# Sums over partitions in four 32-column strips of the array, joined by one ones-product

## What was changed

The array's 128 columns are used as four strips of 32, each writing 32 partitions of a PSUM bank. In a norm, tile 4 * turn + q goes to strip q with 32 columns of ones; ScalarE copies the 128 rows of strip sums into the first squares' place, and a product with the 128x128 ones joins them, after product 2 instead of before it. Every sum is then counted 32 times, which the root's scale takes back. Head, key and group squares go to strips without a join, since each strip's rows are sums of their own; the spreads that read the rows back take them from the strip's 32 partitions (all 128 for keys). Group squares of the first half of tokens move from steps 12 and 13 to step 13, and the second half's are taken two groups at a time.

```diff
         n_scaled, n_sq, n_ss, n_rt, n_r = [sem(f"norm_{n}") for n in ("scaled", "squared", "summed", "root", "rstd")]
+        n_parts, n_part_out = sem("norm_strip_sums"), sem("norm_strip_sums_taken")
+
+        def quarter(q):
+            return slice(32 * q, 32 * q + 32)
+
+        def row_strip(q, r):
+
+            return ident[quarter(q), 32 * q + r:32 * q + r + 1]
 
...
                     do(act.activation(self.squares[kt], halves(xT[:, kt]), ACT.Square), n_sq)
 
+            def take_strips(self, act, do):
+
+                act.wait_ge(n_parts, self.i + 1)
+                do(act.activation(self.squares[0], pair_ap(self.q), ACT.Copy), n_part_out)
+
             def root(self, act, do):
                 act.wait_ge(n_ss, self.roots + 1)
-                do(act.activation(halves(rstd), pair_ap(self.q), ACT.Sqrt, bias=eps, scale=1.0 / D), n_rt)
-
-            def pe(self, pe):
+                do(act.activation(halves(rstd), pair_ap(self.q), ACT.Sqrt, bias=eps, scale=1.0 / (32 * D)), n_rt)
+
+            def pe_strips(self, pe):
+
                 for h in range(2):
                     claim(pe, 2 * self.q + h, n_rt, self.roots + 1)
-                for kt in range(KT):
-                    pe.wait_ge(n_sq, self.tiles + kt + 1)
+                for turn in range(KT // 4):
+                    pe.wait_ge(n_sq, self.tiles + 4 * turn + 4)
                     for h in range(2):
-                        last = pe.matmul(ps[:, 2 * self.q + h, 0:HALF], ones,
-                                         self.squares[kt][:, h], start=kt == 0, stop=kt == KT - 1)
+                        for q in range(4):
+                            last = pe.matmul(ps[quarter(q), 2 * self.q + h, 0:HALF], ones[:, 0:32],
+                                             self.squares[4 * turn + q][:, h], start=turn == 0, stop=turn == KT // 4 - 1)
+                last.then_inc(n_parts, 1)
+
+            def pe(self, pe):
+
+                pe.wait_ge(n_part_out, self.i + 1)
+                for h in range(2):
+                    last = pe.matmul(ps[:, 2 * self.q + h, 0:HALF], ones, self.squares[0][:, h], start=True, stop=True)
                 last.then_inc(n_ss, 1)
...
                 for h in range(2):
                     claim(pe, 6 + h, hs_rt, 1)
-                for j in range(12):
-                    pe.wait_ge(hs_sq, j + 1)
+                for turn in range(3):
+                    pe.wait_ge(hs_sq, 4 * turn + 4)
                     for h in range(2):
-                        last = pe.matmul(ps[0:24, 6 + h, 0:HALF], window[:, 34 - 2 * j:58 - 2 * j],
-                                         nsq[:, j, h * HALF:(h + 1) * HALF], start=j == 0, stop=j == 11)
+                        for q in range(4):
+                            last = pe.matmul(ps[quarter(q), 6 + h, 0:HALF], window[:, 34 - 2 * turn:66 - 2 * turn],
+                                             nsq[:, 4 * turn + q, h * HALF:(h + 1) * HALF], start=turn == 0, stop=turn == 2)
                 last.then_inc(hs_ss, 1)
...
                     for a in range(2):
                         last = pe.matmul(ps[a * HD:(a + 1) * HD, 6 + h, 0:HALF],
-                                         ident[0:24, 2 * j + a:2 * j + a + 1].to_broadcast([24, HD]),
-                                         rq[0:24, h * HALF:(h + 1) * HALF], start=True, stop=True)
+                                         row_strip(j % 4, 2 * (j // 4) + a).to_broadcast([32, HD]),
+                                         rq[quarter(j % 4), h * HALF:(h + 1) * HALF], start=True, stop=True)
                 last.then_inc(hs_bc, 1)
...
-                        norm1.pe(pe)
+                        norm1.pe_strips(pe)
                         in_slot(pe, s)
                         pe.wait_ge(f_turns, TURNS_BEFORE["nsa_in"] + 3)
+                    if u == 0 and j == 3:
+                        norm1.pe(pe)
                     if u == 0 and j == 5:
                         pe.wait_ge(f_turns, TURNS_BEFORE["nsa_in"] + 4)
...
                 if u == 0:
                     act.wait_ge(ca_in, 16)
+                    norm1.take_strips(act, do)
                     norm1.root(act, do)
...
             def key_sums():
                 pe.wait_ge(hs_sq, len(NORMED) + 1)
-                for b in range(NB):
-                    for gp in range(2):
-                        j = 2 * b + gp
-                        last = pe.matmul(ps[0:32, 7, 0:NC], window[:, 34 - 2 * j:66 - 2 * j], kc_sq[:, b, gp],
-                                         start=j == 0, stop=j == 15)
+                for turn in range(4):
+                    for q in range(4):
+                        last = pe.matmul(ps[quarter(q), 7, 0:NC], window[:, 34 - 2 * turn:66 - 2 * turn],
+                                         kc_sq[:, 2 * turn + q // 2, q % 2], start=turn == 0, stop=turn == 3)
                 for gp in range(2):
...
                             before = lambda kt: norm.wait_scaled(pe, j * KH + kt + 1)
                         if v == 0 and j == 2:
+                            norm.pe_strips(pe)
+                            pe.wait_ge(f_turns, t0 + 3)
+                        if v == 0 and j == 3:
                             norm.pe(pe)
-                            pe.wait_ge(f_turns, t0 + 3)
                         if v == 0 and j == 5:
...
             return i + 1 + (i > S_GATED)
 
-        def group_squares_on(pe, h, g):
-            if g == 0:
+        def group_squares_on(pe, h, groups):
+
+            if 0 in groups:
                 claim(pe, 7, n_rt, 4 + h)
-            pe.wait_ge(g_sq, squared(8 + 4 * h + g))
-            for j in range(4 * g, 4 * g + 4):
-                last = pe.matmul(ps[0:GROUPS, 7, 0:HALF], onecol[:, 3 - g:7 - g], SQ[:, j, token_half[h]],
-                                 start=j == 0, stop=j == ST - 1)
-            if g == 3:
+            pe.wait_ge(g_sq, squared(8 + 4 * h + max(groups)))
+            for k in range(4):
+                for g in groups:
+                    last = pe.matmul(ps[quarter(g), 7, 0:HALF], ones[:, 0:32], SQ[:, 4 * g + k, token_half[h]],
+                                     start=k == 0, stop=k == 3)
+            if 3 in groups:
                 last.then_inc(n_ss, 1)
 
         def root_on(act, do, h):
             act.wait_ge(n_ss, 4 + h)
-            do(act.activation(rstd[0:GROUPS, token_half[h]], ps[0:GROUPS, 7, 0:HALF], ACT.Sqrt, bias=eps[0:GROUPS],
-                              scale=float(GROUPS) / SI), n_rt)
+            do(act.activation(rstd[:, token_half[h]], ps[:, 7, 0:HALF], ACT.Sqrt, bias=eps, scale=float(GROUPS) / SI), n_rt)
 
         def invert_on(dve, do, h):
             dve.wait_ge(n_rt, 4 + h)
...
                 return lambda kt: pe.wait_ge(g_out, KT * j + kt + 1)
 
-            group_squares_on(pe, 1, 2)
             one(0, 0, half_ready(0))
-            group_squares_on(pe, 1, 3)
+            group_squares_on(pe, 1, (2, 3))
             one(0, 1, half_ready(1))
             for g in range(GROUPS):
                 kt = 4 * (g % 2) + 3
                 claim(pe, root_bank(g), g_out, ST + 2 * kt + 1 + g // 2)
             pe.wait_ge(n_r, 5)
             for g in range(GROUPS):
-                pe.matmul(ps[:, root_bank(g), 0:HALF], ident[0:GROUPS, g:g + 1].to_broadcast([GROUPS, P]),
-                          rstd[0:GROUPS, n2], start=True, stop=True).then_inc(g_sp, 1)
+                pe.matmul(ps[:, root_bank(g), 0:HALF], row_strip(g, 0).to_broadcast([32, P]), rstd[quarter(g), n2],
```

More of the change, by code:

```diff
@@ L426, in build @@
         n_scaled, n_sq, n_ss, n_rt, n_r = [sem(f"norm_{n}") for n in ("scaled", "squared", "summed", "root", "rstd")]
+        n_parts, n_part_out = sem("norm_strip_sums"), sem("norm_strip_sums_taken")
[3 more added lines that the diff above has]
+            return ident[quarter(q), 32 * q + r:32 * q + r + 1]
         class Norm:
             def __init__(self, i, roots, gain, squares, residual=None, seen=0, q=0, before_square=None):
+                self.i = i
                 self.residual, self.seen = residual, seen
@@ L634, in p1_act @@
                     act.wait_ge(hs_ss, 1)
-                    do(act.activation(halves(rq)[0:24], ps[0:24, 6:8, 0:HALF], ACT.Sqrt, bias=eps[0:24],
-                                      scale=1.0 / HD), hs_rt)
+                    do(act.activation(halves(rq), ps[:, 6:8, 0:HALF], ACT.Sqrt, bias=eps, scale=1.0 / HD), hs_rt)
                 copy_product(act, do, u, 2, in_regs[1])
@@ L696, in at_step @@
                         dve.wait_ge(hs_rt, 1)
-                        do(dve.reciprocal(rq[0:24], rq[0:24]), hs_r)
+                        do(dve.reciprocal(rq, rq), hs_r)
                     if u >= SPREAD_UNIT:
@@ L949, in key_spread @@
                         for a in range(2):
[L950 to L953, removed]
+                            q, r = 2 * (b % 2) + gp, 2 * (b // 2) + a
+                            last = pe.matmul(ps[a * HD:(a + 1) * HD, 6 + i % 2, q * P:q * P + NC],
```

(35 more changed lines are left out.)

## The program it belongs to

```python
def rms_norm(x, g):
    y = x * rsqrt(mean(x * x, axis=-1) + 1e-6)
    return y * g

for layer in (nsa, ssd):
    x = x + layer(rms_norm(x, g_mix))       # 1024 wide: 8 tiles of 128 partitions
    x = x + swiglu(rms_norm(x, g_ffn))
# in nsa: per head of 64
q, k_sel, k_win = rms_norm(q), rms_norm(k_sel), rms_norm(k_win)   # 12 tiles, 2 heads in each
k_cmp = rms_norm(compress_blocks(rows))                            # 8 sequences x 2 group pairs
# in ssd: per group of 512
gated = rms_norm((y * silu(z)).reshape(b, t, 4, 512))              # 16 tiles, 4 in each group
```

## Where the time went without the edit

| what | value |
|---|---|
| time, median of 3 runs | 2383.1 us (2375.05 to 2385.92) |
| the profiled execution's span | 2382.2 us |
| TensorE (PE) busy | 2232.0 us, 94% of the span |
| VectorE (DVE) busy | 1347.7 us, 57% |
| ScalarE (ACT) busy | 513.8 us, 22% |
| GpSimd (POOL) busy | 779.4 us, 33% |
| chain that ended last, by engine | PE 74%, DVE 13%, issue 5%, POOL 3%, ACT 2% |
| chain, by line: products L342, norm sums L469, group squares L2662 | 56%, 1%, 1% |

### One profiled run, no edit

One profiled execution on the slowest core, in us unless ns is written; L12 is line 12 of the kernel. 1 busy time (PEld: TensorE's weight loads), 2 busy tenths in 40 slices (PEclk: granted clock), 3 DMA queues, 4 the chain that ended last, 5 costly groups with the idle time before them and its releaser, 6 DMA issues.

```text
span 2382.2 us, 33633 instructions
## 1 busy us (share of the span) xinstructions
PE 2232.0 (94%) x11942; PEld 1759.9 (74%) x11942; DVE 1347.7 (57%) x2179; ACT 513.8 (22%) x1191; POOL 779.4 (33%) x665
## 2 busy tenths in 40 slices
PE   8999899998898689999999999998788999999999
PEld 7867777876665458888887787886455788888877
DVE  4457778655795135555631278775766445566412
ACT  1202112004575212111100132332552011111000
POOL 3322000003002743443424345543663343343242
PEclk9999999997899789999999999998988999999999
DMA  4234443304003962612212222221430212212022
GB/s 166 77 101 138 128 127 93 120 14 143 26 2 125 341 234 73 228 71 83 84 68 83 96 71 71 90 73 40 177 124 18 95 48 98 80 71 90 31 98 86
DMA packets 87879, 237.10 MB, mean 100 GB/s; under 512 B 11457, under 2 KB 60738, under 8 KB 73378
## 3 DMA queue, kind: packets, MB, share of 16 engines
q1 hardware_dynamic: 66866, 192.48, 22.6%
q0 software_dynamic: 7024, 29.90, 3.8%
q10 hardware_dynamic: 13824, 12.59, 1.7%
HBM read 218.46 MB, written 23.73 MB: 102 GB/s over the span
## 4 chain that ended last, share of the span: by engine, by line
PE 74%; DVE 13%; issue 5%; POOL 3%; ACT 2%; POOLq 1%; SPq 1%; ACTq 1%; DMA 1%; DVEq 0%
PE ps L342 56%; PE ps L986 5%; PE ps L1489 2%; PE ps L1502 1%; PE ps L1522 1%; POOL sbuf L3089 1%; PE ps L1372 1%; DVE sbuf L2472 1%; POOLq L1782 1%; PE ps L897 1%; SPq L824 1%; PE ps L2662 1%; PE ps L469 1%; ACTq L824 1%; POOL sbuf L3083 1%
## 5 line engine op out<-in xcount | busy, mean ns | idle before, releaser
L342 PE MATMUL ps<-sbuf 128*128 128x272 f32 x6048 | 1414.1, 396 | 26.8 <-issue 8.8
L342 PEld LDWEIGHTS ps<-sbuf 128*128 128x128 f32 x6048 | 1156.9, 192 | 281.5 <-issue 15.9
L392 POOL TENSOR_TENSOR sbuf<-sbuf 128x512 f32<-128x512 f32 (+2 forms) x90 | 135.3, 1503 | 745.5 <-PE ps L342 533.7
L361 ACT ACTIVATE sbuf<-ps 128x272 f32<-128x272 f32 x180 | 71.5, 397 | 1119.5 <-PE ps L342 1086.7
L986 PE MATMUL ps<-sbuf 128*128 128x256 f32 (+1 forms) x1280 | 299.9, 394 | 5.8 <-ACT sbuf L1064 4.6
L986 PEld LDWEIGHTS ps<-sbuf 128*128 128x128 f32 x1280 | 244.9, 193 | 58.5 <-issue 6.0
L372 DVE TENSOR_TENSOR sbuf<-sbuf,ps 128x272 f32<-128x272 f32 x90 | 39.4, 438 | 258.3 <-PE ps L342 257.3
L401 POOL TENSOR_TENSOR sbuf<-sbuf 128x512 f32<-128x512 f32 (+2 forms) x90 | 141.4, 1571 | 7.8 <-PE ps L342 1.0
L398 POOL TENSOR_TENSOR sbuf<-sbuf 128x512 f32<-128x512 f32 (+2 forms) x90 | 136.0, 1511 | 12.3 <-DVE sbuf L409 5.3
L393 POOL TENSOR_TENSOR sbuf<-sbuf 128x512 f32<-128x512 f32 (+2 forms) x90 | 134.3, 1493 | 7.1
L380 DVE TENSOR_TENSOR sbuf<-sbuf,ps 128x272 f32<-128x272 f32 x90 | 39.5, 438 | 126.5 <-PE ps L342 125.8
(11 more groups left out here) (362 smaller groups left out, 2320.9 us busy)
## 6 DMA issues: line engine op xcount, KB each, us to landing
sbuf<-w_gu SPq DMA_DIRECT2D x44, 1024.0 KB, 4.9
sbuf<-w_down SPq DMA_DIRECT2D x32, 704.0 KB, 5.3
sbuf<-cmp_pages SPq DMA_DIRECT2D x160, 128.0 KB, 2.4
sbuf<-w_ssd_in SPq DMA_DIRECT2D x20, 1024.0 KB, 4.8
sbuf<-cmp_pages ACTq DMA_DIRECT2D x96, 128.0 KB, 3.6
sbuf<-w_nsa_in SPq DMA_DIRECT2D x9, 1024.0 KB, 5.0
sbuf<-sel_k SPq DMA_DIRECT2D x64, 128.0 KB, 2.6
sbuf<-sel_v SPq DMA_DIRECT2D x64, 128.0 KB, 4.3
```

Of the source, the lines that this page charges most:

```text
L342: last = pe.matmul(ps[:, bank_of(u, j), 0:HALF], a[:, kt * P:(kt + 1) * P], b[:, kt], start=kt == 0, stop=kt == kts - 1)
L361: do(act.activation(dst, bank_in(u, j), ACT.Copy), f_copied)
L392: do(pool.tensor_tensor(sv[:, 0], a21, a22, ALU.add), f_sums)
```

## Forecast, written ahead of the run

The prediction took TensorE to set the pace where the change acts, its matmuls carrying 74% of the chain that ended last. Savings of 2.3 + 3.7 + 6.7 + 2 + 6.5 = 21 us gave 2362 us, with 2352 to 2377 holding 8 times in 10.

## Timing with the edit

Change in run time: -1.0%.

The changed kernel took 2357.8 us (2351.9 to 2360.0, 4 runs) against 2380.9 us before (2375.1 to 2385.9, 4 runs): 23.1 us faster by these medians; the estimated ratio is 0.9898, 95% interval 0.9877 to 0.9918, which is 20 to 29 us.

What follows compares the result with a forecast made beforehand.

Steps and rivals of the forecast that it cites:

- Strips with 272 moving columns overlap at about 62 ns a record: Norm strip sums: four strips run at once, about 62 ns a record in place of 234 ns at full width.
- The rival, that they do not: Strips with 272 moving and 32 weight columns do not overlap; joins and copies add time: some 2389 us; chance of slower 0.05.
- Norms give 2.3 + 3.7 + 0 + 0 = 6 us: Four norms: first norm capped near 2.3 us, SSD input stage 3.7 us, both feed-forward stages 0.
- 0 saved: Both feed-forward stages: the next products wait for VectorE's and GpSimd's sums, not the norm, so 0 us gained.
- Head sums give 8.4 us, 6.7 kept: Head sums, wholly on the chain: 11.2 to 2.8 us, 8.4 saved, some 6.7 reaching the end.
- The discount for the next, DMA-fed stage: After the head sums: the next stage's DMA-fed start cuts the 8.4 us saved to some 6.7 us.
- Key sums give 2 us: Key sums: 3.7 to 1.0 us, of which 2 us kept.
- Group squares keep 6.5 us: Group squares: 17.2 us in all to about 5.6, amid GpSimd and VectorE waits, so 6.5 us kept.
- Nothing was put in the sum for the clock elsewhere: Whole kernel: the forecast sum covers norms, head, key and group sums only, with no term for TensorE's clock.

## Afterwards

### Why the prediction was right, and where its sum was not

The forecast was 2362 us, and 2357.8 was measured. **The main cause of the gain is that four sums in different strips run at once: in the head and norm sums a record cost 62 to 64 ns and not 234. This reaches the end where the products behind wait for the sum, above all at the head sums, which fell from 11.2 to 2.9 us: each of four profiles with their strips issued in turn is 9.9 us shorter from there to the next stage. The head, key and group sums carry the whole measured gain; a kernel with these changed and the norms left at full width was as fast as the full change (2358.2 us against 2361.7 on the same chip, 2380.4 before).** The traces place some 14 us of the gain; the rest is not tied to any instruction, so that the total came within 5 us of the forecast is in part luck. The terms, one by one:

1. *Strips with 272 moving columns overlap at about 62 ns a record.* Right. The rival, that they do not, is out: issued strip after strip, the same head-sum matmuls took 8.5 us and not 3.0, so the order over strips makes the gain. The kernel took 2370.1 us in that order.

2. *Norms give 2.3 + 3.7 + 0 + 0 = 6 us.* Wrong in sum. The SSD input stage gave 3.4 us in each of four profiles with strips (from its dt product to the main products 132.95 us with the norms alone, 136.40 before). The first norm gave 1.9 us in three of them and 0.2 in the fourth, where its join and the products around it ran at a lower clock (granted 0.60 in the 4 us from 21.0, in the profile after 1.00); the unchanged products behind it vary by up to 3.3 us, so that the head sums start at 127.3 to 130.3 us with strips in the norm and at 128.6 to 130.2 without. The failed step is "0 saved" in the feed-forward stages: the time that TensorE no longer spends on the norm becomes waiting (0.9 us before, 5.1 us after, 1.35 for VectorE and 3.77 for GpSimd), and behind the wait its clock is at the lower level in 6 of 8 stages profiled, never in the 8 with full-width norms. Each of the 6 lost 1.7 to 3.0 us; the other two lost nothing. By these rows the four norms together gave between -0.4 and 3.7 us a profile. With only the norms changed the kernel took 2381.3 us, 2379.4 before: zero within the interval. The Trainium skill, page "TensorE: Matmul & The Clock Gate", section "HAM oscillation — how this bites in real kernels", tells of a loop in which the matmul engine's wait for DMA sends its clock back to half. The records here agree in 6 of 8 stages, with waits for VectorE and GpSimd (granted 0.50 to 0.72 in the 6 us after the wait, 1.00 with full-width norms), and not in the other two, where the same wait left the clock at 1.00.

3. *Head sums give 8.4 us, 6.7 kept.* Right, and cautious: 8.3 us in place and 1.6 more because the products amid the spreads ran at full clock (the first 8 records took 2.03 us in all four profiles with the head sums in strips by turns, 3.42 to 3.59 in the three without). The discount for the next, DMA-fed stage was not needed: its DMA issues came 9.9 us earlier after the start of the head sums. With the head sums alone in strips the kernel took 2372.5 us and gained 6.9.

4. *Key sums give 2 us.* Right in place: VectorE is through the key spreads 2.2 us earlier in all five profiles with these sums in strips. In two of the five, that of the changed kernel among them, the products behind them then ran at a lower clock and gave it back. With only the key and group sums in strips these products took (start us, us, what)

```profile
421.63 3.73 PE ps L906 x32
425.36 7.01 PE ps L993 x32
```

as in the kernel before (3.73 and 7.02 us), and in the profile after

```profile
411.27 4.79 PE ps L923 x32
416.06 9.29 PE ps L1010 x32
```

at a granted clock of 0.76 and not 1.00: 3.3 us lost.

5. *Group squares keep 6.5 us.* Mis-sized: about 2.3 us from the scan to the last feed-forward stage. TensorE's busy time in them fell by 9.3 us, but the first half of the tokens is summed while the scan waits for GpSimd and VectorE. On the chain of the kernel before it holds 5.59 us, and in the profile after it is not on the chain at all, yet from the step before it to the spread behind it the scan takes 39.6 us and not 39.9: waits for VectorE and GpSimd took its place, and time on the chain was not time to be saved. The second half's two groups, four matmuls each, run after a wait at the lower clock (granted 0.50, before 0.69), so they took 3.8 us and not the 1.9 that full clock would give (16 records of 234 ns, two at a time), and the products behind them took 6.70 us for 16 records, 5.59 before. Of the 2.3 us, 1.2 lie in later products at a higher granted clock (0.86 over 11 us, before 0.75).

6. *Nothing was put in the sum for the clock elsewhere.* What the traces place is 9.9 + 2.2 + 2.3 = 14.4 us for the head, key and group sums, before the 3.3 us lost behind the key sums in some profiles. The kernel with these three changed and full-width norms gained 22.2. The other 8 us are not tied to any instruction; part of them may be TensorE's clock. In the rest of the key and value compression, whose code is unchanged, the profile before and the one after show the following (stretch, us, then busy us and records of PE, PEld, DVE, ACT and POOL, the granted clock, the DMA share and GB/s):

```profile
435.00:553.00 118.00, 111.35 (x499) 91.92 (x497) 74.47 (x69) 12.25 (x19) 0.53 (x1) 0.91 0.14 43
```

```profile
426.00:535.00 109.00, 102.82 (x497) 84.79 (x496) 73.74 (x69) 11.87 (x18) 0.53 (x1) 0.98 0.15 46
```

and the changed kernel in its second profile, from the first to the last instruction of the same stretch:

```profile
425.52:540.68 115.16, 109.17 (x497) 90.20 (x495) 73.34 (x68) 11.63 (x18) 0.53 (x1) 0.93 0.15 44
```

Between the same two instructions the kernel before takes 116.9 us and the changed one 108.6 and 115.2, at granted clocks of 0.91, 0.98 and 0.93. The other kernels lie between: with head sums alone 113 us (0.94), with key and group sums alone 115 (0.93), with all but the norms 110 (0.97). Two profiles of one kernel differ by 6.6 us here, so chance of the execution alone can make most of the 8.3 us between the first two. How much of the unplaced gain the change causes all the same, by moving work against the clock's changes, stays open. So the forecast held with two terms some 10 us too high (norms, group squares), one 3 us too low (head sums), and about 8 us that it did not have.

### What to carry to other kernels

Sums over partitions with few output rows go to different column strips, issued in turn over the strips: here four cost about as much as one. Read first what the products behind the sum wait for: where they wait for another engine anyway, a shorter sum only makes TensorE idle, and the products after the idle time may run at the lower clock. A sum's time on the chain is no measure either: the 5.59 us of group squares that left the chain gave 0.4. Here the norms at full width cost nothing (2358.2 us against 2361.7). Strips in the first norm and the SSD norm alone, which gained 1.9 and 3.4 us in place, were not tried.

### What was not expected of the hardware

- Between the norm and its products TensorE waited 5.1 us in place of 0.9. In 6 of 8 stages granted clocks of 0.50 to 0.72 followed over the next 6 us, and cost 1.7 to 3.0 us each; in the other two the clock stayed at 1.00.
- The same 24 head-sum matmuls (48 records) took 3.0 us or 8.5 us, by their order over the strips.
- One stretch of the changed kernel took 108.6 and 115.2 us in two profiles, with granted clocks of 0.98 and 0.93, and executions of the kernel before differed on one chip by up to 20 us (2369.8 to 2389.9).
